# Hybrid decoder layer on eight cores: short VectorE jobs of a slot ahead of its second dense jobs in a ring of three PSUM banks

**Profile.** The page is one execution under the profiler, slowest core; times in us unless marked ns, Lnnn a source line. Parts: engine busy times, 40 slices in busy tenths (PEclk is TensorE's granted clock), DMA queues, the critical chain, the costliest instruction groups (busy, mean ns, idle before and its releaser), DMA issues.

```text
span 1846.0 us, 32239 instructions; the slowest of 8 cores (1816.2 to 1846.0 us)
## 1 busy us (share of the span) xinstructions
PE 1700.8 (92%) x10193; PEld 853.7 (46%) x10193; DVE 906.4 (49%) x1788; ACT 648.8 (35%) x1116; POOL 553.5 (30%) x810
## 2 busy tenths in 40 slices
PE   5999999999998798799888979779999999999997
PEld 1454464564554344334333434334445556556545
DVE  3562333235542377677786666643254323333345
ACT  3421111113345466466565647702221111111343
POOL 1676110018736355444544443311010100100000
PEclk9999999999999899889898989989989999999999
DMA  9901615021264855535554467566060600600112
GB/s 194 191 25 47 103 24 80 1 37 42 64 152 131 146 114 124 127 89 127 124 119 97 114 116 143 116 204 150 9 103 1 104 1 1 103 1 1 42 42 106
DMA packets 129949, 162.18 MB, mean 88 GB/s; under 512 B 22172, under 2 KB 99964, under 8 KB 127980
## 3 DMA queue, kind: packets, MB, share of 16 engines
q1 hardware_dynamic: 105484, 104.44, 22.1%
q0 software_dynamic: 24304, 55.69, 17.6%
HBM read 160.73 MB, written 48.83 MB: 114 GB/s over the span
## 4 chain that ended last, share of the span: by engine, by line
PE 79%; DVE 6%; issue 6%; ACT 3%; DMA 3%; SPq 1%; POOL 1%; DVEq 0%; ACTq 0%; POOLq 0%
PE ps L403 17%; PE ps L437 16%; PE ps L430 16%; PE ps L1100 11%; PE ps L1620 6%; PE ps L1113 3%; PE ps L332 2%; DMA x<-xT 2%; PE ps L1833 1%; DVE h L340 1%; PE ps L1172 1%; PE ps L1213 1%; PE ps L1223 1%; PE ps L1192 1%; PE ps L1175 1%
## 5 line engine op out<-in xcount | busy, mean ns | idle before, releaser
L430 PE MATMUL ps<-h,arena 128*128 128x464 bf16 (+1 forms) x1760 | 358.8, 346 | 9.3 <-DVE h L340 6.5
L493 DVE TENSOR_TENSOR arena<-ps,arena 128x464 bf16<-128x464 f32 (+1 forms) x220 | 131.4, 597 | 468.4 <-PE ps L437 390.1
L437 PE MATMUL ps<-h,arena 128*128 128x464 bf16 (+1 forms) x1760 | 355.3, 345 | 0.0
L461 ACT ACTIVATE arena<-ps 128x464 f32<-128x464 f32 (+1 forms) x220 | 114.6, 522 | 649.0 <-PE ps L430 630.0
L403 PE MATMUL ps<-arena 128*128 128x464 bf16 (+1 forms) x1760 | 326.1, 344 | 3.8 <-DVE arena L493 2.3
L1100 PE MATMUL ps<-h,arena 128*128 128x512 bf16 (+1 forms) x1280 | 265.1, 361 | 18.8 <-DVE arena L1500 7.3
L477 DVE SCALAR_TENSOR_TENSOR x<-ps,x 128x464 f32<-128x464 f32 (+1 forms) x320 | 190.8, 598 | 121.9 <-PE ps L403 114.8
L430 PEld LDWEIGHTS ps<-h,arena 128*128 128x128 bf16 x1760 | 173.3, 99 | 160.2 <-issue 15.7
L403 PEld LDWEIGHTS ps<-arena 128*128 128x128 bf16 x1760 | 172.2, 98 | 150.4 <-issue 7.5
L437 PEld LDWEIGHTS ps<-h,arena 128*128 128x128 bf16 x1760 | 173.5, 99 | 145.5 <-issue 1.1
L1100 PEld LDWEIGHTS ps<-h,arena 128*128 128x128 bf16 x1280 | 110.2, 102 | 148.7 <-issue 53.6
(11 more groups left out here) (265 smaller groups left out, 2006.1 us busy)
## 6 DMA issues: line engine op xcount, KB each, us to landing
x<-esc SPq DMA_DIRECT2D x32, 384.0 KB, 7.3
x<-ssd SPq DMA_DIRECT2D x64, 192.0 KB, 5.3
ssds<-x SPq DMA_DIRECT2D x64, 192.0 KB, 3.7
arena<-ffn_wg POOLq DMA_DIRECT2D x22, 512.0 KB, 11.9
arena<-ffn_wu POOLq DMA_DIRECT2D x22, 512.0 KB, 14.2
arena<-ffn_wd POOLq DMA_DIRECT2D x22, 512.0 KB, 23.3
arena<-w_ssd POOLq DMA_DIRECT2D x8, 1024.0 KB, 15.2
x<-x_scr SPq DMA_DIRECT2D x8, 1024.0 KB, 17.3
```

What stands on the lines that cost most here:

```text
L430: mm = pe.matmul(pg[:, :w], wg_s(b, fc)[:, kc * 128:(kc + 1) * 128], h[:, kc, t0:t0 + w], start=(kc == 0), stop=(kc == 7))
L437: mm = pe.matmul(pu[:, :w], wu_s(b, fc)[:, kc * 128:(kc + 1) * 128], h[:, kc, t0:t0 + w], start=(kc == 0), stop=(kc == 7))
L461: act.activation(out=sg[n % 2][:, :w], in_=ps[n % 2][:, :w], func=AF.Silu).then_inc(sem("sgd"), 1)
L493: dve.tensor_tensor(out=actb[T % 2][:, fc, :w], in0=ps[2 + n % 2][:, :w], in1=sg[n % 2][:, :w], op=ALU.mult).then_inc(sem("prod"), 1)
```

**Old kernel.**

- median of 3 runs: 1837.97 us (1832.13, 1837.97, 1977.58)
- profiled execution: its own time, its span: 1847.03 us, 1846.0 us
- cores' spans, granted TensorE clock: 1816.2 to 1846.0 us, 0.954 to 0.97
- busy: PE, PEld, DVE, ACT, POOL: 1700.8, 853.7, 906.4, 648.8, 553.5 us

**Task.**

```python
h = rms(x); p = h @ w_in          # S5 u | SSD z | SSD xBC | SSD dt
# S5: 32 groups x 16 channels, each drives a 64-dim complex diagonal state
bu = einsum('blgh,gph->lbgp', u, bbar)
state = associative_scan(abar, bu)           # over positions
y5 = Re(C state) + D u;  v = gelu(y5);  o5 = v * sigmoid(v @ w_glu + b_glu)
# SSD: 24 heads x 64, 4 groups, state 128, chunks of 128 tokens
xbc = silu(causal_conv4(xBC)); dt = softplus(dt)
y = (C B^T * decay) (x dt) + C h_chunk exp(acum);  h_next = decay*h + B^T (x dt)
ys = rmsnorm((y + D x) * silu(z));  x += concat(o5, ys) @ w_out
```

**Change tried.** The list of jobs is sorted so that in every slot the jobs of place 3 stand ahead of those of place 2, and TensorE runs them in that order. ScalarE does s5_state_act (a copy for the sy jobs) and the jobs of place 3 ahead of those of place 2. VectorE's and the Pool engine's order stay as they were.

```diff
             add_jobs((K_, 3), ("smp", g_, 0, 16 * g_ + s_ - 1))
+    jobs.sort(key=lambda j: (-1, 0) if j[0][0] == "pre" else (j[0][0], (0, 1, 3, 2)[j[0][1]]))
     jobs_at = {}
@@ ssd_pe
             for k in d[1:]:
                 diff_pe(k)
             if K <= NK_:
+                run_jobs_pe((K, 3))
                 run_jobs_pe((K, 2))
-                run_jobs_pe((K, 3))
@@ ssd_act
             for k in d[1:]:
                 exp_act(k)
-            run_jobs_act(jobs_at.get((K, 2), []))
             s5_state_act(K)
             run_jobs_act(jobs_at.get((K, 3), []))
+            run_jobs_act(jobs_at.get((K, 2), []))
             if K < NK_ and (s or K == 0) and 16 * g + s < 64:
                 hsb_act(16 * g + s)
             gelu_act(K, 1)
```

**Estimate beforehand.** TensorE's queue and the three-bank ring were taken to bound the kernel between about 640 and 1220 us. New waits of +24 us less gains of 17 us made about +7 us, all in the mixer stage: 1845 us, range 1822 to 1872.

**Outcome.** The edit cost 4.2% of the run time.

| | before | after |
|---|---|---|
| median of the runs | 1836.66 us | 1907.76 us |
| ratio, with its 95% interval | | 1.0422 [1.0327, 1.0518] |
| profiled execution: its own time, its span | 1847.03, 1846.0 us | 1929.51, 1928.4 us |
| cores' spans | 1816.2 to 1846.0 us | 1892.6 to 1928.4 us |
| cores' granted TensorE clock | 0.954 to 0.97 | 0.933 to 0.952 |

The account below looks back on a forecast made before the run.

Parts of the forecast that it names:

- the new waits: Mixer stage: dense jobs wait for banks VectorE holds, about 10 us in sbu slots plus 14 us with a scale_dve, +24 us.
- the four named: Largest single TensorE waits, about 640 to 1220 us: 7.3, 6.6, 6.4 us behind VectorE's S5 evacuations, 8.4 us behind ScalarE's.
- gains of 17 us: Mixer stage: savings behind sums of squares and from VectorE's smaller backlog, together -17 us.
- The step on the sums of squares: Three free ring places follow a sum of squares, saving most of its 8.4 us and about as much in smaller waits.
- few us more: VectorE starts the next slot with less backlog, saving a few us more.
- The way in which the prediction could end on the other side: If VectorE's smaller backlog counts, most S5 waits and one of 1.22 us go; about 1820 us.
- ScalarE's new order: Rival for the loss: ScalarE's later dense evacuations, state copies and exp in each slot cost the time; no chance given.
- The clock is a part: Rival: TensorE's lower granted clock, 0.88 in the stage against 0.92, is most of the loss; no chance given.

**Why the prediction was wrong.**

The prediction was 1845 us, within 2% of before, in a range of 1822 to 1872 us. Measured were 1907.76 us, ratio 1.0422 [1.0327, 1.0518].

**The main cause.** TensorE's dense jobs now stand right behind jobs whose PSUM banks VectorE frees only after its chunk work of the slot. TensorE's waits behind these evacuations rose from 33 to 96 us on core 0, and from between 33 and 35 us to between 96 and 99 us over the eight cores, of a stage that grew by 76 us on core 0. VectorE comes to its banks no later than before (4.7 against 4.9 us behind late_pe's state matmul, mean of 52 slots). Two runs place it: with the swap only in the slots that have an S5 job (sbu or sy) the kernel took 1898.07 us, ratio 1.0345 [1.0327, 1.0362], 63 us more than before; with the swap only in slots that have neither S5 job nor scale_dve it took 1841.04 us, a single time, beside 1840.03 to 1853.06 us of the kernel before.

**The step that failed: the new waits were priced at +24 us and rose by 63 us.** The mechanism was named: the first or second dense job would want a bank of an sbu or sy before VectorE had freed it. The price was 0.7 to 1.7 us in nine or ten sbu slots and 2 us in seven slots with a scale_dve. Three things were mis-sized:
- A dense job was taken as 1.6 to 1.9 us. That holds for a projection (8 matmuls, 1.89 us). Of the 81 dense jobs that moved only 30 are projections; 33 are convolutions (4 matmuls, 1.03 us) and 18 sums of squares (3 matmuls, 0.81 us). TensorE comes to the held bank that much sooner.
- Kinds of slot were left out. Slots with an sy but without a scale_dve were priced at nothing, though sy, sy and smp take all three banks and the first dense job behind them waits. So were slots with a scale_dve but no S5 job: in one of them the third job behind the smp waits 2.47 us and the slot takes 8.4 instead of 4.9 us. And the slots with an S5 job and a scale_dve are ten, not seven, when those at s = 2 and 3 are counted too. On core 0 the 76 us lie as follows: S5 slots without a scale_dve 37 us (20 us with an sbu, 13 us with an sy, 3 us where the two are neighbours), forecast 10; S5 slots with one 18 us, forecast 14; scale_dve without S5 job 13 us and all others 8 us, forecast nothing.
- The clock was left out. About half of the waits of some 2 us are followed by matmuls at half speed, and longer ones too: a convolution of 1.03 us took 1.87 us in a stretch with a granted clock of 0.54, and over the stage the clock fell from 0.92 to 0.88 and TensorE's busy time rose by 18 us for the same work. The Trainium skill, page "TensorE: Matmul & The Clock Gate", section "A second HAM failure mode: psum-queue depth-cycling", describes small idle stretches between matmul groups that cycle through PSUM banks, and the clock going back and forth with them. The trace agrees in kind: more waits between jobs that share the banks, and a lower mean clock.

Two readings were off beside this, and change little: the longest row of waits in the kernel before was not one of the four named but 11.1 us behind exp_act (after the change 13.6 us on core 0), and TensorE was busy 86% of the stretch read, not 87%.

**Of the gains of 17 us some 11 came.** The step on the sums of squares held: a convolution's waits behind their evacuation went from 8.4 to 0.3 us, and all waits behind ScalarE's evacuations from 34.9 to 23.6 us. The "few us more" from VectorE's smaller backlog did not come. VectorE spends the time waiting: 96.8 us instead of 63.2 us for the state matmul of late_pe. The way in which the prediction could end on the other side, 1820 us by that smaller backlog, rested on this step and fell with it.

**What the rivals explain.** That ScalarE's new order is the cause is not borne out: TensorE's waits behind its evacuations fell, VectorE does not come later to its banks, and the new order in the 27 slots without S5 job and scale_dve cost next to nothing. No run changes ScalarE's order alone. The clock is a part, 18 us of busy time, and follows the waits; no run was made that changes the clock alone. The place of scale_dve is a cost of its own: moved behind the evacuations in 12 slots, it brings the changed kernel from a ratio of 1.0422 to 1.0241 [1.0201, 1.0281] and the kernel before to 0.9884 [0.9833, 0.9936]. In the stage it gives 22 us in the changed kernel and 16 us in the kernel before (means of the cores), so little of it belongs to the swap. With it moved in both, the swap still costs 65.6 us. And freeing the banks sooner by putting the evacuations ahead of hadd_dve and y_dve cut the waits behind them to 43 us but took 1938.25 us (ratio 1.0596), because ScalarE's state copy then waited 194.8 instead of 56.2 us for hadd_dve. How much of the loss a free bank at no other cost would return is therefore not shown.

**What to carry to other kernels.**

In this ring of three banks what counts is how soon the third job behind is due against how late in its own queue the evacuating engine comes to the bank. Put the jobs whose evacuation stands late in a busy engine's queue last, so that the other engine's dense work and the next slot's opening pass before their banks are wanted. The Trainium skill, page "Perfetto Trace Analysis", section "Matmuls", asks that independent groups rotate through banks so that one's evacuation overlaps the next one's matmuls. Both orders rotate through the same three banks. The traces show the overlap for most jobs of the old order, with 33 us of waits behind VectorE's evacuations, and for fewer of the new one, with 96 us. Price such a reordering job by job with each job's own duration, in every kind of slot, and add what the clock takes after each new wait. Look also at the evacuating engine's own order: here moving three operations behind the evacuations gave 1.2% without any swap.

**What the runs showed of the hardware that was not expected.**

Single waits of some 2 us in otherwise dense TensorE work often had half speed behind them, but not always. On core 0 of the changed kernel the granted clock was 1.00 from 834 to 843 us:

```profile
834.00:843.00 9.00, 7.45 (x60) 3.28 (x58) 6.20 (x16) 7.31 (x11) 3.65 (x5) 1.00 0.52 90
```

Then TensorE waited 1.67 us for ScalarE, did short matmuls, and the convolution behind them already ran at half speed (its row, at 844.60, with 1.87 us at full length, 1.03 us before the wait):

```profile
843.51 0.41 PE L1124 MATMUL ps<-arena 128*64 128x256 bf16 x4 [1.67 <-ACT x L1287]
```

From 843 to 853 us the granted clock was 0.54, near the lower of the levels of 1.2 and 2.4 GHz. A longer wait of 2.85 us, later in the same stage, had full speed behind it: the projection took 1.89 us, and the granted clock was 1.00:

```profile
1112.13 1.89 PE L1101 MATMUL ps<-h,arena 128*128 128x512 bf16 x8 [2.85 <-DVE arena L1501]
```

```profile
1112.00:1116.00 4.00, 3.87 (x37) 1.93 (x37) 1.07 (x4) 1.87 (x3) 0.47 (x1) 1.00 0.50 84
```

Of the 21 waits of about 2 us (1.4 to 2.9 us) of this stage on core 0 that began at the full clock, 11 had the lower clock behind them and 10 had not. What sets the two apart is not shown.
